# Four-layer encoder trunk on one core: where the tiles lie in SBUF

### Which function is being tuned?

```python
for layer in range(DEPTH):                      # DEPTH = 2
    h = rms_norm(x, mix_norm[layer])
    if layer % 2 == 0:                          # gated recurrence + spatial gating
        mix = even_mixer(h, w_ab_in, ..., w_ab_out)     # 2048 -> 6144 -> 2048
    else:                                       # sliding-window attention
        mix = window_attention(h, w_qkv, ..., w_c_out)  # 2048 -> 2560, 2048 -> 2048
    x = x + mix
    x = x + swiglu(rms_norm(x, ffn_norm[layer]), w_ffn_in[layer], w_ffn_out[layer])
return rms_norm(x, final_norm)                  # swiglu: 2048 -> 2 x 5632 -> 2048
```

### What does the change do?

The region of placed tiles begins at a multiple of 2048. The small tables and `consts` are placed behind the large tiles; `bias` and the scratch region keep their order and overlaps.

```diff
+LINE = 2048
 RING = 8
 RAWS = 4
@@
-        place = [nc.sbuf_base + 31 - (nc.sbuf_base + 31) % 32]
+        place = [-(-nc.sbuf_base // LINE) * LINE]
@@
         xT_hi = sb("xT_hi", [P, KT, T], F32R)
         xT_lo = sb("xT_lo", [P, KT, T], F32R)
+        KB = 1024
+        bias_at = place[0]
+        scratch = bias_at + 8 * KB
+        place[0] = scratch + 76 * KB
         consts = sb("consts", [P, N_CONST, P])
         junk = sb("junk", [P, W])
@@
         relv = sb("relv", [32, 192])
-        bias_at = place[0]
-        bias = sb("bias", [P, C_KV, 2, 2, P])
-        scratch = place[0]
+        small_end = place[0]
+        bias = sb("bias", [P, C_KV, 2, 2, P], at=bias_at)
         bvn = sb("bvn", [P, 1024], at=bias_at)
-        KB = 1024
@@
-        assert end <= nc.sbuf_usable_end, (end, nc.sbuf_usable_end)
+        assert end == scratch + 76 * KB and small_end <= nc.sbuf_usable_end, (end, small_end, nc.sbuf_usable_end)
```

### What does the profiler show before the change?

The page is one execution under the profiler, slowest core; times in us unless marked ns, Lnnn a source line. Parts: engine busy times, 40 slices in busy tenths (PEclk is TensorE's granted clock), DMA queues, the critical chain, the costliest instruction groups (busy, mean ns, idle before and its releaser), DMA issues.

```text
span 2104.6 us, 26598 instructions
## 1 busy us (share of the span) xinstructions
PE 2087.2 (99%) x9626; PEld 1728.7 (82%) x9626; DVE 1232.7 (59%) x1402; ACT 989.8 (47%) x1227; POOL 56.0 (3%) x106
## 2 busy tenths in 40 slices
PE   8999999999999999999999999999999999999998
PEld 6888888888888888888888887888888888888886
DVE  5656777555555655556557477545555555656555
ACT  6745555544444444444445466554443444434443
POOL 0000000000000000000000000001000000000000
PEclk9999999999999999999999999999999999999999
DMA  7754444577666766667655644566667666676662
GB/s 262 233 181 164 159 145 152 184 225 215 197 220 200 221 203 199 215 199 228 203 191 177 192 149 139 172 210 218 213 204 223 200 204 212 202 220 202 207 208 100
DMA packets 213401, 413.05 MB, mean 196 GB/s; under 512 B 14720, under 2 KB 19616, under 8 KB 213216
## 3 DMA queue, kind: packets, MB, share of 16 engines
q1 hardware_dynamic: 202832, 386.97, 56.8%
q0 software_dynamic: 6720, 20.98, 3.5%
q10 hardware_dynamic: 3792, 4.34, 0.7%
HBM read 397.95 MB, written 14.15 MB: 196 GB/s over the span
## 4 chain that ended last, share of the span: by engine, by line
PE 97%; DVE 1%; ACT 1%; DMA 0%; issue 0%; ACTq 0%; SPq 0%
PE ps L1155 93%; PE ps L1262 1%; PE ps L1181 1%; ACT probs L626 1%; PE ps L1473 0%; PE ps L1448 0%; DVE w_lo L698 0%; DMA x<-in_x 0%; DVE probs L1031 0%; PE ps L1298 0%; PE ps L1275 0%; PE ps L1215 0%; PE ps L1235 0%; PE ps L1461 0%; PE ps L1222 0%; PE ps L1284 0%
## 5 line engine op out<-in xcount | busy, mean ns | idle before, releaser
L698 DVE TENSOR_TENSOR w_lo<-raw,w_hi 128x1024 fp32r<-128x1024 f32 x728 | 868.5, 1221 | 526.7 <-ACT w_hi L361 524.8
L361 ACT ACTIVATE w_hi<-raw 128x1024 fp32r<-128x1024 f32 x728 | 757.8, 1059 | 816.9 <-PE ps L1155 600.7
L1155 PE MATMUL ps<-w_hi,xT_hi 128*128 128x512 f32 x1952 | 763.5, 391 | 1.1 <-DVE xT_lo L717 1.1
L1155 PE MATMUL ps<-w_hi,xT_lo 128*128 128x512 f32 x1952 | 760.4, 390 | 0.0
L1155 PE MATMUL ps<-w_lo,xT_hi 128*128 128x512 f32 x1952 | 760.4, 390 | 0.0
L1155 PEld LDWEIGHTS ps<-w_hi,xT_hi 128*128 128x128 f32 x1952 | 367.1, 188 | 78.3 <-DVE xT_lo L717 1.5
L1155 PEld LDWEIGHTS ps<-w_hi,xT_lo 128*128 128x128 f32 x1952 | 367.0, 188 | 76.6
L1155 PEld LDWEIGHTS ps<-w_lo,xT_hi 128*128 128x128 f32 x1952 | 367.2, 188 | 75.3
L1155 PE MATMUL ps<-w_lo,h0T_hi 128*128 128x512 f32 x640 | 252.1, 394 | 0.0
L1155 PE MATMUL ps<-w_hi,h0T_hi 128*128 128x512 f32 x640 | 251.1, 392 | 0.0
L1155 PE MATMUL ps<-w_hi,h0T_lo 128*128 128x512 f32 x640 | 248.4, 388 | 0.0
(11 more groups left out here) (178 smaller groups left out, 1017.5 us busy)
## 6 DMA issues: line engine op xcount, KB each, us to landing
raw<-in_w_ffn_in SPq DMA_DIRECT2D x352, 512.0 KB, 4.5
raw<-in_w_ffn_out SPq DMA_DIRECT2D x176, 512.0 KB, 4.5
raw<-in_w_ab_in SPq DMA_DIRECT2D x96, 512.0 KB, 4.7
raw<-in_w_qkv SPq DMA_DIRECT2D x40, 512.0 KB, 4.4
raw<-in_w_ab_out SPq DMA_DIRECT2D x32, 512.0 KB, 4.4
raw<-in_w_c_out SPq DMA_DIRECT2D x32, 512.0 KB, 4.7
hid_dram<-hid_blk POOLq DMA_DIRECT2D x20, 512.0 KB, 3.2
hid_rows<-hid_dram POOLq DMA_DIRECT2D x80, 128.0 KB, 5.0
```

Of the source, the lines that this page charges most:

```text
L361: act.activation(w_hi[:, s, :], raw[:, s % RAWS, :], ACT.Copy).then_inc(hi_ready, 1)
L698: dve.tensor_tensor(w_lo[:, s, :], raw[:, s % RAWS, :], w_hi[:, s, :], ALU.subtract).then_inc(lo_ready, 1)
L1155: ins = pe.matmul(banks[:, t, :], a[:, k0 + h, ts], w[:, s, h * W:(h + 1) * W], start=first and h == 0 and i == 0, stop=last and h == 1 an ...
```

### How fast was the old version?

| | before |
|---|---|
| time, median of 3 runs | 2106.48 us (2106.2 to 2107.31) |
| profiled execution, its own time | 2106.43 us |
| its span | 2104.6 us |
| TensorE matmul (PE) busy | 2087.2 us, 99% |
| TensorE weight load (PEld) busy | 1728.7 us, 82% |
| VectorE (DVE) busy | 1232.7 us, 59% |
| ScalarE (ACT) busy | 989.8 us, 47% |
| moved by DMA | 413.05 MB, 196 GB/s |
| granted TensorE clock, mean | 0.999 |

### Faster or slower?

The kernel needs nearly the same time, 0.25% less.

| | before | after |
|---|---|---|
| time, median of 11 runs each | 2106.48 us (2105.63 to 2107.31) | 2101.17 us (2099.74 to 2103.45) |
| ratio | | 0.9975, 95% interval 0.9967 to 0.9983 |
| profiled execution, its own time / span | 2106.43 / 2104.6 us | 2099.74 / 2097.9 us |

The change saves 5.3 us by the medians; the interval stands for 3.6 to 7.0 us. The two profiled executions differ by 6.7 us, and so does the span; the one of the kernel after is the fastest of its eleven.

A forecast was written before the change was run, and what follows sets the result against it. The prediction took TensorE to bound the kernel, so only matmul spacing counts. From 2106.5 us it took 6.6 us (2880 x 2.3 ns), giving 2099.9, so 2100 us, range 2094 to 2107.

The forecast's parts named there:

- TensorE bounds the whole span and every nanosecond of spacing is paid in full: Whole kernel: TensorE busy 2087.2 of 2104.6 us, waiting only in the first microseconds; the change counts only through matmul spacing.
- The slower spacing of the scratch matmuls belongs to where the tile lies, and goes away: Matmuls on h0T, h1T, mixT, mixB: 0.2290 us falls to xT's 0.2267; 2880 x 2.3 ns = 6.6 us saved.
- The rival: Feed-forward: 2.3 ns comes from its pattern (short sums, other PSUM banks); nothing moves, 2106.5 us; chance within 0.2% 0.32.
- The tile's own address is the price, since 576 is an odd multiple of 64 and 1152 a multiple of 128: Scratch tiles as stationary operands: their address, 576 past a multiple of 2048, costs 2.3 ns a matmul.
- xT matmuls unchanged: Matmuls with stationary operand from xT: expected to keep their spacing of 0.2267 us.
- 1152 is harmless: raw, w_hi, w_lo, x, xT at 1152 past a multiple of 2048, a multiple of 128: said to cost nothing already.
- Rows of the moving operand that no longer cross a multiple of 2048 might gain: Moving tiles' 2048-byte rows: possible further gain outside the sum, 8.7 us per nanosecond on 8736 large matmuls.

### Why the prediction came out right in time and wrong in one step

**The main cause of the measured 5.3 us** is the distance between the two tiles that TensorE reads, not the alignment of either. Before, the weights (w_hi, w_lo) began at 1152 past a multiple of 2048 and the scratch tiles (h0T, h1T, mixT, mixB) at 576: 576 apart, a multiple of 512 plus 64. Matmuls with a stationary operand from scratch, 2880 in all, started every 0.2290 us on average, as read on h0T. After the change both begin at multiples of 2048, and those on h0T start every 0.2267 us. 2880 x 2.3 ns = 6.6 us, inside the interval of 3.6 to 7.0 us. The two profiled executions differ by 6.7 us, but the one after is the fastest of its eleven.

| what was laid where (bytes past a multiple of 512) | distance modulo 512 | spacing, us | time, us |
|---|---|---|---|
| after: moving 0, stationary 0 | 0 | 0.2267 | 2101.17 |
| before with 64 bytes ahead of scratch: 128, 128 | 0 | 0.2267 | 2101.22 |
| after with everything 64 on: 64, 64 | 0 | 0.2267 | 2100.86 |
| before, scratch tiles only: 128, 64 | +64 | 0.2290 | 2106.48 |
| after with the weights 64 on: 64, 0 | +64 | 0.2289 | 2119.09 |
| after with stationary tiles 32 on: 0, 32 | -32 | 0.2333 | 2156.17 |
| after with stationary tiles 64 on: 0, 64 | -64 | 0.2333 | 2156.01 |
| after with stationary tiles 128 on: 0, 128 | -128 | 0.2324 | 2148.39 |

In the row of the kernel before only the third of the large matmuls that reads scratch tiles pays; in the last four rows all 8736 are laid at the distance shown.

Point by point:

- **TensorE bounds the whole span and every nanosecond of spacing is paid in full: right.** Its busy time fell by 7.1 us, that of VectorE, ScalarE and GpSimd stayed within 0.1 us. It did not wait in the first microseconds alone, as was read: it also waited 1.0 us for VectorE in the attention layer, in both kernels, which changes nothing in the sum. With the stationary tiles 64 bytes off the weights, PE busy rose to 2136.9 us and the time went along, to 2156.01 us.
- **The slower spacing of the scratch matmuls belongs to where the tile lies, and goes away: right**, for the number that was read from the trace (2.3 ns on average, 2880 matmuls, 6.6 us). The rival, that it came from the pattern of the down projections (short sums, other PSUM banks), falls: h0T now runs at 0.2267 us in the same pattern.
- **The tile's own address is the price, since 576 is an odd multiple of 64 and 1152 a multiple of 128: wrong. This is the step that failed.** With every tile at 64 past a multiple of 2048 the kernel took 2100.86 us, so such an address costs nothing; with all operands at multiples of 128 but the stationary ones 128 bytes further on it took 2148.39 us, so alignment to 128 saves nothing either. The trace of before could not tell the two readings apart: it held one place for the weights and two for the stationary tiles, so the address of the tile and its distance to the weights changed together. That the time came out all the same was luck: the change put both tiles at multiples of 2048, which is free by either reading.
- **xT matmuls unchanged: right**, but for another reason than "1152 is harmless": xT and the weights had the same offset already, distance 0.
- **Rows of the moving operand that no longer cross a multiple of 2048 might gain: they do not.** With only 64 bytes of padding in the old layout, rows still crossing, the time was 2101.22 us against 2101.17.
- The median gained 5.3 us and not 6.6; the interval holds both, and no run here separates them.

**What is shown and what is only argued.** That the distance counts is shown, and that other traffic is not the cause: with the stationary tiles 64 bytes off the weights, the spacing was 0.2331 us in a stretch in which VectorE, ScalarE and GpSimd all rested, 0.2333 us over a stretch of 6.30 us in which VectorE worked for 2.56 and ScalarE for 2.68 us, and 0.2333 us in one in which DMA moved nothing. How TensorE loses the time is not shown. The traces do show that weight load and matmul run at the same time. TensorE's weight loads and matmuls of the kernel before, from the timeline of all engines:

```profile
904.88 0.39 PE L1155 MATMUL ps<-w_lo,h0T_hi 128*128 128x512 f32 x1
904.88 0.19 PEld L1155 LDWEIGHTS ps<-w_hi,h0T_lo 128*128 128x128 f32 x1
905.11 0.39 PE L1155 MATMUL ps<-w_hi,h0T_lo 128*128 128x512 f32 x1
905.12 0.19 PEld L1155 LDWEIGHTS ps<-w_hi,h0T_hi 128*128 128x128 f32 x1
```

In these rows each weight load starts within 0.01 us of the start of a matmul and takes 0.19 us, and the matmuls start 0.23 us apart. The loss is not in the loads' own durations (188 ns on average for the loads of xT and h0T pieces, in the kernel before, after, and with the stationary tiles 64 bytes off the weights); it shows in the spacing. Nor is the loss even: the three forms of matmul on h0T had the same distance modulo 512 in the kernel before, and the change took 5 and 3 ns off two mean durations and put 1 ns on the third, 2.3 ns off on average. The granted clock, 0.998 to 0.999 in every profile here, has no part in it.

Open: whether the period is 256 or 512 bytes, since no run had the moving tile at +128, +192 or 256 from the stationary one; why +64 costs a third of -64, and -128 less than -64; and whether other dtypes or shapes pay the same.

### What carries over to other kernels?

In a kernel bound by back-to-back matmuls that each load new weights, as this one with 128 x 512 fp32r (the only shape compared here), give the tiles that feed the moving and the stationary operand starts that differ by a multiple of 512 bytes: here that was worth 5.3 us of 2106, and the worst layout tried cost 55 us, 2.6%. Aligning each tile to a round number is one way to get it, but 64 bytes of padding did the same. To find such a cost, compare the distances between starts of like matmuls whose operands come from different tiles; then vary one place at a time and both together, since a trace of one layout cannot tell an address from a distance.

### What was not expected of the hardware?

- The spacing of 128 x 512 fp32r matmuls with a weight load each depends on the distance between their operands in SBUF: 0.2267 us at multiples of 512, 0.2289 to 0.2290 at +64, 0.2333 at -32 and -64, 0.2324 at -128.
- It depends on the sign: 64 bytes one way cost 2.2 to 2.3 ns a matmul on average, 64 the other way 6.6 ns.
- The absolute address did not matter between the layouts tried: the large tiles at 64 past a multiple of 2048 took 2100.86 us, at multiples 2101.17 us, and at 1152 and 640 past one 2101.22 us.
